# Moving rows read from last column to first, and from other places modulo 256 bytes, in both feed-forwards and one unit of normed features

## What was changed

`tiles_by_k` gets a step. With a step of -1 the moving row and the destination are both read and written from column 511 down to column 0, so that each sum still lands in its own column. Three callers pass -1: `down` in the first feed-forward (`g`), the first unit of retention (`un`), and the second half of each quarter of the second feed-forward (`u`). All other calls stay at step 1, among them `late_low_unit`, which moves the same `un` rows.

Three nameless paddings move tiles: `g_hi` and `g_lo` (and `ft`, `pos_i` behind them) now start 64 bytes above a multiple of 256, `un_hi` and `un_lo` 192 bytes above one, `u_hi` and `u_lo` (and `out_sb`) 128 bytes above one. The order of the instructions on each engine, and their waits, are the same in both kernels.

```diff
         ff_mem = ExitStack()
+        sbuf("off_g", [P, 16], at=ff_mem)
         g_hi = sbuf("g_hi", [P, 12, S], F32R, at=ff_mem)
         g_lo = sbuf("g_lo", [P, 12, S], F32R, at=ff_mem)
         ft = sbuf("ft", [P, 3, S], at=ff_mem)
         pos_i = sbuf("pos_i", [P, S], I32, at=ff_mem)
+        sbuf("off_un", [P, 32], at=ff_mem)
         un_hi = sbuf("un_hi", [P, KD, S], F32R, at=ff_mem)
         un_lo = sbuf("un_lo", [P, KD, S], F32R, at=ff_mem)
...
+        sbuf("off_u", [P, 32])
         u_hi = sbuf("u_hi", [P, KD, S], F32R)
         u_lo = sbuf("u_lo", [P, KD, S], F32R)
         out_sb = sbuf("out_sb", [P, QT, D])
...
-            def pair_unit(u, slot, xs, made=None):
+            def pair_unit(u, slot, xs, made=None, step=1):
...
-                tiles_by_k([(bank[2 * slot + n][:], P * n) for n in range(2)], slot, 256, xs, made)
+                tiles_by_k([(bank[2 * slot + n][:], P * n) for n in range(2)], slot, 256, xs, made, None, step)
...
-            def tiles_by_k(dsts, slot, row, xs, made=None, inside=None):
+            def tiles_by_k(dsts, slot, row, xs, made=None, inside=None, step=1):
...
-                            last = nc.tensor.matmul(dst, a, b, start=k == n == 0, stop=k == last_k and n == 2)
+                            last = nc.tensor.matmul(dst[:, ::step], a, b[:, ::step], start=k == n == 0, stop=k == last_k and n == 2)
...
-                        tiles_by_k([(bank[2 * slot][:], 0)], slot, P, g[:n], (sem("hidden"), done))
+                        tiles_by_k([(bank[2 * slot][:], 0)], slot, P, g[:n], (sem("hidden"), done), None, -1)
...
                         tiles_by_k([(bank[n][:], P * n) for n in range(2)], 0, 256, un, (sem("un_made"), 0),
-                                   lambda k: norm_sum(1) if k == 5 else None)
+                                   lambda k: norm_sum(1) if k == 5 else None, -1)
...
-                        pair_unit(u + 4 + k, k % 2, g, (sem("mlp_made"), 8 * i))
+                        pair_unit(u + 4 + k, k % 2, g, (sem("mlp_made"), 8 * i), -1)
```

## The computation

```python
# first layer, its feed-forward
h2 = rms_norm(x, norm2_g) * (1.0 + scale2) + shift2
ff = (silu(h2 @ w_ff1) * (h2 @ w_ff3)) @ w_ff2        # inner width 2816
x = x + gate2 * ff
# second layer
h = rms_norm_2(x, norm_mix)
proj = h @ w_in                                       # retention, latent attention, gates
...
h2 = rms_norm_2(x, norm_mlp)
x = x + square(relu(h2 @ w_up)) @ w_down              # inner width 4096
```

## The kernel as it stood

| | |
|---|---|
| median of 3 runs | 1975.66 us (1975.64 to 1977.84) |
| the profiled execution's own time | 1977.24 us |
| its span, first to last instruction | 1975.5 us |
| mean granted TensorE clock | 0.998 |
| PE busy | 1945.3 us, 98% |
| PEld busy | 1592.9 us, 81% |
| DVE busy | 1078.3 us, 55% |
| ACT busy | 807.5 us, 41% |
| DMA | mean 101 GB/s |

### One profiled run, no edit

The page is one execution under the profiler, slowest core; times in us unless marked ns, Lnnn a source line. Parts: engine busy times, 40 slices in busy tenths (PEclk is TensorE's granted clock), DMA queues, the critical chain, the costliest instruction groups (busy, mean ns, idle before and its releaser), DMA issues.

```text
span 1975.5 us, 24284 instructions
## 1 busy us (share of the span) xinstructions
PE 1945.3 (98%) x9208; PEld 1592.9 (81%) x9208; DVE 1078.3 (55%) x1739; ACT 807.5 (41%) x1358; POOL 117.9 (6%) x138
## 2 busy tenths in 40 slices
PE   7999999999999999999999999999999999999998
PEld 6778776788888888888888888878888888888887
DVE  6687878555433543475555555466654463434354
ACT  5343556534322223343232323587752342322343
POOL 3140000002000000200000000000000200000010
PEclk9999999999999999999999999999999999999999
DMA  9842212222333322322222222211223432323321
GB/s 374 321 173 86 65 46 104 65 85 86 91 96 92 110 85 87 109 81 86 87 84 85 85 86 74 66 56 50 61 91 102 132 103 87 106 92 99 99 93 64
DMA packets 196579, 199.64 MB, mean 101 GB/s; under 512 B 7547, under 2 KB 170448, under 8 KB 194064
## 3 DMA queue, kind: packets, MB, share of 16 engines
q1 hardware_dynamic: 192416, 175.15, 28.1%
q0 software_dynamic: 4080, 23.40, 3.0%
HBM read 194.33 MB, written 4.19 MB: 100 GB/s over the span
## 4 chain that ended last, share of the span: by engine, by line
PE 92%; DVE 4%; ACT 3%; issue 1%; DMA 1%; SPq 0%; DVEq 0%; ACTq 0%
PE bank L776 47%; PE bank L1285 4%; PE bank L1037 4%; PE bank L741 4%; PE bank L866 4%; PE bank L852 3%; PE bank L1545 3%; PE bank L1357 2%; PE bank L1086 2%; PE bank L896 1%; PE bank L1263 1%; PE bank L1274 1%; PE bank L1305 1%; PE bank L1221 1%; PE bank L979 1%; PE bank L1133 1%
## 5 line engine op out<-in xcount | busy, mean ns | idle before, releaser
L1661 ACT ACTIVATE w_hi<-raw 128x2048 fp32r<-128x2048 f32 (+4 forms) x164 | 283.2, 1728 | 402.0 <-PE bank L776 292.9
L2428 DVE TENSOR_TENSOR w_lo<-raw,w_hi 128x2048 fp32r<-128x2048 f32 (+4 forms) x163 | 336.7, 2066 | 147.6 <-ACT w_hi L1661 145.8
L776 PE MATMUL bank<-h_hi,w_hi 128*128 128x512 f32 x864 | 337.2, 390 | 0.0
L776 PE MATMUL bank<-h_hi,w_lo 128*128 128x512 f32 x864 | 336.1, 389 | 0.0
L776 PE MATMUL bank<-h_lo,w_hi 128*128 128x512 f32 x864 | 336.1, 389 | 0.0
L776 PEld LDWEIGHTS bank<-h_lo,w_hi 128*128 128x128 f32 x864 | 162.2, 188 | 34.0 <-issue 0.5
L776 PEld LDWEIGHTS bank<-h_hi,w_hi 128*128 128x128 f32 x864 | 162.2, 188 | 33.8 <-issue 0.5
L776 PEld LDWEIGHTS bank<-h_hi,w_lo 128*128 128x128 f32 x864 | 162.2, 188 | 33.8
L776 PE MATMUL bank<-u_hi,w_hi 128*128 128x512 f32 x256 | 99.6, 389 | 0.0
L776 PE MATMUL bank<-u_lo,w_hi 128*128 128x512 f32 x256 | 99.6, 389 | 0.0
L776 PE MATMUL bank<-u_hi,w_lo 128*128 128x512 f32 x256 | 99.6, 389 | 0.0
(11 more groups left out here) (580 smaller groups left out, 4140.5 us busy)
## 6 DMA issues: line engine op xcount, KB each, us to landing
raw<-in_w_in SPq DMA_DIRECT2D x49, 1024.0 KB
raw<-in_w_ff SPq DMA_DIRECT2D x44, 512.0 KB
raw<-in_w_up SPq DMA_DIRECT2D x16, 1024.0 KB
raw<-in_w_down SPq DMA_DIRECT2D x16, 1024.0 KB
raw<-in_w_o SPq DMA_DIRECT2D x8, 1024.0 KB
raw<-in_w_br SPq DMA_DIRECT2D x8, 1024.0 KB
raw<-in_w_in SPq DMA_DIRECT2D x13, 512.0 KB
raw<-in_w_ff SPq DMA_DIRECT2D x8, 768.0 KB
```

The source lines that it names most:

```text
L776: last = nc.tensor.matmul(dst, a, b, start=k == n == 0, stop=k == last_k and n == 2)
L1661: nc.scalar.activation(w_hi[:, slot, 0:width], raw[:, slot, 0:width], ACT.Copy).then_inc(hi_done, 1)
L2428: v.tensor_tensor(w_lo[:, slot, 0:width], raw[:, slot, 0:width], w_hi[:, slot, 0:width].bitcast(F32), ALU.subtract).then_inc(lo_done, 1)
```

## On the chip

About level: a run takes 0.48% more time than it did.

| | before | after |
|---|---|---|
| median | 1975.68 us (4 runs) | 1985.51 us (4 runs, 1985.33 to 1987.04) |
| ratio | | 1.0048, 95% interval 1.0036 to 1.006 |
| profiled execution, time and span | 1977.24, 1975.5 us | 1985.68, 1983.9 us |

The kernel is 9.8 us, 0.5%, slower. That is beyond the 0.2% which the prediction drew as its line, on the side of rival B.

What follows compares the result with a forecast made beforehand. PE was taken as the bound, with a matmul starting every 226.7 ns. Step, places, other engines and tail summed as 0 + 0 + 0 + 0, put on the median: 1975.7 us, range 1958 to 2013 us.

Steps and rivals of the forecast that it cites:

- the 0.2%: What the kernel's measurement can tell from no change: some 4 us, or 2.9 ns on each of 1344 matmuls.
- rival B: Place or turn makes `g`, `u`, `un` matmuls need the stream's start again: 13.0 ns each, +18.1 us, 1993.8 us; chance 0.20.
- The forecast itself: Neither order nor place matters to the matmul stream, since the walk is generated per column: 1975.7 us; chance 0.46.
- the prediction's own sign: Prediction wrong if starts in a `u` stretch are off 226.7 ns by more than 3, or PE idles between units.
- What bounds the kernel: PE, in two long uninterrupted matmul stretches, one start every 226.7 ns; no other engine near enough to take over.
- The step of -1: Downward walk in 1344 matmuls of `u`, `g`, `un`: bounded by -17.5 and +273.2 us, taken as zero.
- The places: 1392 matmuls moving rows from 64, 128 or 192 bytes above a multiple of 256: at most +37.2 us, taken as zero.
- 13.0 ns: Part of each 226.7 ns matmul start that doesn't depend on the number of columns; 512 columns take 213.7 ns.
- Rival A: Downward walk loses the fast float32r rate and falls to plain fp32's 430 ns per matmul: +273.2 us, 2248.9 us; chance 0.20.
- C: The fixed piece of each matmul shrinks, at most to nothing: -17.5 us, 1958.2 us; chance 0.14.
- The other engines: ACT and DVE writing the moved `g_hi`, `g_lo` rows: even a tenth longer hides behind the matmuls, so zero.
- The tail: Output DMA from `out_sb` at 128 bytes: an eighth more on 3.1 us would be 0.4 us; taken as zero.

Runs made afterwards that it cites:

- experiment 2: The changed kernel with the paddings removed and the step of -1 kept, so only the direction differs from the kernel before: 1984.67 us, ratio 1.0045.
- experiment 11: Against the kernel before, `w_hi`, `w_lo` and `u` start 128 bytes above a multiple of 256, all rows forward: 2010.49 us, 34.9 us slower.
- experiment 1: The changed kernel with all three callers back at step 1 and the paddings kept, so only the places differ: 1984.43 us, ratio 1.0036.
- experiment 5: Against the kernel before, `g` and the first `un` unit read downwards and write upwards, `u` reads upwards and writes downwards, all aligned: 1979.79 us.

## Looking back

### Why the prediction was right and wrong

The range (1958 to 2013 us) holds the 1985.5 us, and the time came from rival B's side, to which it gave 0.20. The forecast itself, no change with 0.46, was wrong: by the prediction's own sign, starts off 226.7 ns by more than 3, it fails with 233.3. That the range holds the time is owed to the rivals inside it, not to the mechanism that was forecast.

- *What bounds the kernel*: right. PE was never idle in these stretches, so 9.5 us of dearer matmuls became 9.5 us in the chain, and no other engine took over. (The DMA share in the earlier trace rows is 0.32 to 0.42, where the prediction says 0.31; nothing rests on it.)
- *The step of -1, taken as zero*: wrong, this is one of the two steps that failed. It measures 6.7 ns per matmul over 512 columns, 1344 x 6.7 = 9.0 us (experiment 2), all on the reading side. The argument that four columns which follow one another are still neighbours was about the row alone. What the row meets in reading, the runs don't show; by experiment 11 the weight load beside it is the likely partner.
- *The places, taken as zero*: wrong, the other step. 768 matmuls at 6.7 ns, 528 at 2.3 and 96 at 6.7 make 7.0 us in experiment 1; its stretches show 1.4 + 5.1, and 0.4 in the `un` units behind the first. The reason given, that places which are multiples of 64 tear no group of 16 columns apart, doesn't count: 128 is as dear as 48.
- *The sum of the two*: they don't add up. In the changed kernel all 1392 matmuls stand at one price, 1392 x 6.7 = 9.3 us.
- *Rival B*: right that place and direction each cost something per matmul, but it isn't a fixed piece (2.3 to 10.8 ns by place, a small gain over 256 columns); mis-sized, 13.0 ns taken for it where 6.7 were measured, so that its 18.1 us were twice the truth, and the 233.3 ns lie under the 240 to 253 that it announced. Its test was that if the place is the cause both `un` units would have it, and if the direction only the first; both had it, which would have cleared the direction. Only experiment 2 showed that the direction costs as much and is hidden behind the place. B's picture, a start of the stream that is needed once more, has nothing for it: it would not have depended on where the weights lie.
- *Rival A*, the plain rate, and *C*, a gain: no stretch of one kind over 512 columns in any run had a mean under 226.4 ns or over 237.5 where nothing interrupted it. The writing side, for which A had quoted the Trainium skill, costs nothing (experiment 5).
- *The other engines*: right. ACT wrote a row of `g_hi` in 632 ns and DVE one of `g_lo` in 693 ns from the moved places, against 632 and 692.
- *The tail*: right within its 0.4 us. The last pieces of the output landed in 3.4 us instead of 3.1 in each run with `out_sb` at 96 or 128, and in 3.1 in all others.

### What to carry to other kernels

Where PE is the bound and rows of 512 float32r columns move past weights loaded beside them, put the moved rows and the weights at the same place modulo 256 bytes, and walk the rows upwards; the price of not doing so was 1 to 5% of each such matmul, and it changes no instruction and shows as no wait. Equal places were tried at 0 and at 128 bytes, in this kernel alone; over 256 columns the same things saved 1.2 to 1.5 ns. A stretch's time in the chain of waits by its number of matmuls finds it; the page's busy shares hardly move. When two edits each might explain a cost, run each alone: here both did, and neither could be seen behind the other.

### What the runs showed that was not expected

- The price of a place depends on the partner. Weights moved by 128 bytes made rows that had not moved 6.7 ns dearer each, and rows at 128 as cheap as aligned ones (experiment 11).
- Reading a row of 512 columns downwards costs 6.7 ns at any place that is a multiple of 16 bytes, writing the bank downwards nothing (348.21 us for 1536 matmuls, as before), and over 256 columns reading and writing downwards saves 1.5 ns (7.81 against 7.91 us for 66). Weights moved by 128 bytes save 1.2 ns there, too (7.83 us).
- The order of places isn't simple: 64 bytes costs 2.3 ns, 16 bytes 5.0, 48 bytes 6.7, 4 bytes 10.8. With a difference of 128 bytes, `h` took 233.3 ns in the last three quarters of the second feed-forward and 232.4 ns in the first feed-forward of experiment 11, so something beyond the difference has a part. Why 6.7 ns, why zero still leaves 13.0 ns that don't depend on columns, why half rows gain, and whether it is two reads that meet, stays open.
- An output tile at 96 or 128 bytes above a multiple of 256 lengthened a DMA of 128 KB from 3.1 to 3.4 us, in all four runs that had one.
